# A two-layer block on eight cores: four instruction blocks of layer 1 joined into one, with its copies and splits reordered, and layer 2's own-row squares summed earlier

## What was changed

The three block boundaries within layer 1 go, so that one block holds what four held; in the places where the boundary gave the order, explicit waits stand instead. In the chunked mixer the copy of the turned keys and the masked copy of the scores come ahead of a split of a weight slab. The turn of the mixer's output and the first `ga` gate slab move behind the attention's first scores `z(0)`. In the output mix, the products of the two early slabs, the rounding of the mix and the splits change places. In layer 2 the own rows' squares are summed ahead of the small slab, which is the second; their mean and scale come around the diagonals of all rows; the third slab's split goes ahead of the copy of the row of roots; and of the two pairs of idle matmuls one matmul stays. The diff is shown without the indentation that the joining changes.

```diff
...
                 pool_chain.step(pool, pool.memset(scT[:, :, :], 0.0))
+                state["scores_cleared"] = pool_chain.n
 
...
         gates_read = state["banks"]
-        with nc.Block(no_gpsimd_drain=True) as block:
             @block.sync
...
                         i = t * HH + h
+                        if i % 4 == 0:
+                            pe.wait_ge(bank_read, gates_read - (3 if i < HH else 1) + i // 4 % 2)
                         mm = pe.transpose(by4(0, 4)[:, i, :], fk[:, h * T + t * P:h * T + (t + 1) * P], ident[:, :])
                 mm.then_inc(ke_turned, 1)
+                pe.wait_ge(qk_turned, 5)
                 for t in range(NT):
...
                     gate_slab(pe, SIG_HG + i, GATE_BANKS[i])
-                pe.wait_ge(bank_read, gates_read + 4)
-                for t in range(NT):
-                    pe.wait_ge(o_scaled, t + 1)
-                    for h in range(HH):
-                        mm = pe.transpose(by4(4, 4)[:, h * 2 + t, :], hO[:, t * HH + h, :], ident[:, :])
-                mm.then_inc(o_turned, 1)
-                gate_slab(pe, SIG_GA, 0)
 
...
                 act.preload_act_table_set(SIGMOID_SET)
-                split_hi(act, SIG_HG + 1)
                 act.wait_ge(ke_turned, 1)
                 act.activation(keN, by4(0, 4), ACT.Copy).then_inc(keN_ready, 1)
+                split_hi(act, SIG_HG + 1)
                 for t in range(NT):
...
                 split_hi(act, SIG_GA + 1)
-                gate_copy(act, SIG_GA, 0)
 
...
             def _(dve):
-                split_lo(dve, SIG_HG + 1)
                 dve.wait_ge(sc_done, 1)
+                dve.wait_ge(pool_chain.sem, state["scores_cleared"])
                 dve.copy_predicated(scT[:, :, :], hmask[:, :].bitcast(U32).unsqueeze(1).to_broadcast([P, NT * HH, P]),
                                     by4(4, 4)).then_inc(scT_ready, 1)
+                split_lo(dve, SIG_HG + 1)
                 wide = lambda k, c: dec[:, k, :].rearrange("p (h c) -> p h c", c=4)[:, :, c:c + 1] \
...
                 for h in range(HH):
-                    dve.scalar_tensor_tensor(
+                    o = dve.scalar_tensor_tensor(
                         out=ohT[:, h, :], in0=psum[:, 4 + h // 2, (h % 2) * T:(h % 2 + 1) * T],
...
                         in1=proj[:, SIG_HG + h // 2, (h % 2) * T:(h % 2 + 1) * T], op0=ALU.mult, op1=ALU.mult)
+                o.then_inc(Sp_ready, 1)
                 split_lo(dve, SIG_GA + 1)
...
         out_split = sem("mixer_output_split")
-        with nc.Block(no_gpsimd_drain=True) as block:
             @block.sync
...
 
+                pe.wait_ge(o_copied, NT)
                 z(0)
+                pe.wait_ge(bank_read, gates_read - 1)
+                for t in range(NT):
+                    pe.wait_ge(o_scaled, t + 1)
+                    for h in range(HH):
+                        mm = pe.transpose(by4(4, 4)[:, h * 2 + t, :], hO[:, t * HH + h, :], ident[:, :])
+                mm.then_inc(o_turned, 1)
+                gate_slab(pe, SIG_GA, 1)
+                pe.wait_ge(Sp_ready, 4)
                 z(1)
...
                     r(g)
-                    if g >= 1:
                         pe.wait_ge(bank_read, gates_read + g)
...
                 act.preload_act_table_set(LN_EXP_SET)
+                act.wait_ge(ms_ready, NT)
                 logs(0)
+                gate_copy(act, SIG_GA, 1)
                 logs(1)
...
 
-        with nc.Block(no_gpsimd_drain=True) as block:
             @block.sync
...
             def _(pe):
+                pe.wait_ge(so_out, NGRP - 1)
                 project(pe, s_hg + N_EARLY_OUT, 4 - N_EARLY_OUT, turned_slab, src_b, read=out_banks)
                 pe.wait_ge(out_split, 3)
+                pe.wait_ge(bank_read, out_banks)
                 project(pe, s_sb, 4, turned_slab, src_in, before=4 - N_EARLY_OUT, read=out_banks)
 
+            def round_mix(act, i):
+
+                act.wait_ge(mix_ready, i + 1)
+                act.activation(flat(src_b[0], i), flat(mix, i), ACT.Copy).then_inc(mix_hi, 1)
+
             @block.scalar
...
                     split_hi(act, s + 1)
+                    if s > s_sb:
+                        round_mix(act, s - 1 - s_sb)
                     if s == s_hg + N_EARLY_OUT:
+                        act.wait_ge(so_out, NGRP)
                         split_os.hi(act)
...
                         act.activation(out_gates(2), out_gates(2), ACT.Sigmoid).then_inc(sig_ready, 1)
-                    if s >= s_sb:
-                        i = s - s_sb
-                        act.wait_ge(mix_ready, i + 1)
-                        act.activation(flat(src_b[0], i), flat(mix, i), ACT.Copy).then_inc(mix_hi, 1)
 
...
                         dve.wait_ge(sig_ready, 2)
+                    else:
                         for e in range(N_EARLY_OUT):
...
                                       ALU.mult).then_inc(bank_read, 1)
+                split_lo(dve, s_sb + 1)
                 for i in range(4):
-                    split_lo(dve, s_sb + i + 1)
                     dve.wait_ge(slab_used, s_sb + i + 1)
...
                     dve.sem_inc(bank_read, 1)
+                    split_lo(dve, s_sb + i + 2)
                     dve.wait_ge(mix_hi, i + 1)
...
             def _(pool):
+                pool.wait_ge(so_done, NGRP)
                 pool_chain.step(pool, pool.memset(all_ones[:, :], 1.0))
...
                     split_hi(act, s_wo + i + 1)
+                    if i == 0:
+                        round_mix(act, 3)
                     if i == 2:
...
 
-                split_lo(dve, s_wo + 1)
                 split_lo(dve, s_wo + 2)
...
                 mm.then_inc(slab_used, 1)
+                mix_norm.sum(pe, 6)
                 one(SL_SMALL, small_slab)
                 last_norm.spread(pe, all_ones[:, :], last_diag, 5)
-                mix_norm.sum(pe, 6)
-                keep_warm(pe, 2, 7)
                 mix_norm.turn(pe, 6)
-                keep_warm(pe, 2, 7)
+                keep_warm(pe, 1, 7)
                 one(SL_SW, turned_slab)
...
                 split_lo(dve, s_w2 + 1)
-                last_norm.diags(dve, last_diag)
                 mix_norm.mean(dve, 6)
-                last_norm.row(dve, last_row[:, :], 5)
+                last_norm.diags(dve, last_diag)
                 mix_norm.scale(dve)
                 split_lo(dve, s_w2 + 2)
+                last_norm.row(dve, last_row[:, :], 5)
                 mix_norm.gain(dve, 6)
```

More of the change, by code:

```diff
@@ L769, in build @@
[L769 to L774, removed]
@@ L775, in build @@
-        sq_ready, ms_ready = sem("hg_squares_ready"), sem("hg_square_sums_ready")
-        GATE_BANKS = (6, 7, 4, 5)
-        gates_read = state["banks"]
-        with nc.Block(no_gpsimd_drain=True) as block:
+            end_slabs(n_win)
+            keN = E1[:, :].rearrange("p (i d) -> p i d", d=HD)
+            hS = CUM[:, 0:HH * P].rearrange("p (h v) -> p h v", h=HH)
+            hSp2 = sb("hSp2", [P, D], ctx=hg)
+            hSp = [v.rearrange("p (h v) -> p h v", v=P) for v in
+                   (resets[:, 0:D], resets[:, D:2 * D], hSp2[:, :])]
@@ L779, in _ @@
+            sq_ready, ms_ready = sem("hg_squares_ready"), sem("hg_square_sums_ready")
+            GATE_BANKS = (6, 7, 4, 5)
+            gates_read = state["banks"]
             @block.sync
@@ L920, in build @@
[L920 to L937, removed]
@@ L938, in build @@
-        gates_read = state["banks"]
-        out_split = sem("mixer_output_split")
-        with nc.Block(no_gpsimd_drain=True) as block:
+            end_slabs(5)
+            hg.close()
+            sbx = ExitStack()
+            osT = sb("osT", [P, SH // 2, T], ctx=sbx)
+            to_line("src_b", sbx)
+            src_b = [sb(n, [P, KD, T], F32R, ctx=sbx) for n in ("inH2", "inL2")]
+            sbk = ExitStack()
+            sba = ExitStack()
+            C3 = 3 * P
+            NH_G, N_SETS = 2, 3
@@ L941, in _ @@
+            S_IDLE, N_EARLY_OUT = SIG_GA + 1, 2
+            assert S_IDLE + 1 + NGRP == n_win + N_GATES + N_EARLY_OUT
+            gates_read = state["banks"]
+            out_split = sem("mixer_output_split")
             @block.sync
@@ L1068, in _ @@
                         o.then_inc(out_split, 1)
[L1069 to L1098, removed]
@@ L1363, in build @@
-        A_ = {n: sem("na_" + n) for n in ("s_done", "c_done", "max_ready", "exp_ready", "scaled", "t_done",
-                                          "pT_ready", "o_done")}
-        hid_parts = kc2[:, 0, 0, :]
-        gV = lambda t, h: proj2[:, SL_GV + h // 2, t * 256 + (h % 2) * GV:t * 256 + (h % 2 + 1) * GV]
-        rows = lambda h: slice((h % 2) * GD, (h % 2 + 1) * GD)
-        group = lambda g: slice(g * ND, (g + 1) * ND)
-        two = lambda r, sl: proj2[r, sl, :].rearrange("p (a t) -> p a t", a=2)
@@ L1379, in build @@
-        SC_BANK, PTC_BANK = (7, 4), (2, 7)
-        c_scores = lambda g: psum[:, 2 + g, 448:448 + NCMP]
-        with nc.Block(no_gpsimd_drain=True) as block:
```

(201 more changed lines are left out.)

352 lines of the change are left out of this document (95 added, 257 removed).

## The program it belongs to

```python
def first_block(x, ...):                      # layer 1, x is [1, 256, 1024], f32
    proj = rms_norm(x, norm1_gain) @ w_in
    hq, hf, hi, hg, sq, sk, sv, ga, gb = split_cols(proj, IN_SPLITS)
    o_hg = rms_norm(hgrn2_mixer(hq, hf, hi, lower_bounds), hg_out_norm)   # chunks of 64
    y_hg = (o_hg * sigmoid(hg)) @ w_hg_out
    o_sb = stick_breaking(rms_norm(heads(sq)), rms_norm(heads(sk)), heads(sv))
    y_sb = o_sb @ w_sb_out
    x = x + (sigmoid(ga) * y_hg + sigmoid(gb) * y_sb) @ w_o
    gate, up = split_cols(rms_norm(x, norm2_gain) @ w_ffn_in, ...)
    return x + (silu(gate) * up) @ w_ffn_out

def second_block(x, mem, ...):                # layer 2
    hn = rms_norm(x, norm_mix)
    # one projection gives the parts of both mixers
    h = x + concat(gla_mixer(...), nsa_mixer(...)) @ w_out
    h = h + cross_attn(rms_norm(h, norm_xattn), rms_norm(mem, norm_mem), ...)
    h = h + peer_ffn(rms_norm(h, norm_ffn), ...)   # top 16 of 16384 experts for each of 8 heads
    return rms_norm(h, norm_final)
```

## Baseline

| | us |
|---|---|
| median of 3 runs | 763.86 |
| lowest to highest | 763.78 to 764.2 |
| the profiled execution's own time | 766.17 |
| its span on the slowest core (core 7) | 764.4 |
| spans of all cores | 758.8 to 764.4 |
| TensorE matmul busy | 701.4 (92%) |
| VectorE busy | 451.9 (59%) |
| ScalarE busy | 317.0 (41%) |
| mean granted clock, core 7 | 0.921 |

### Its profile

How to read it: one execution, slowest core, us unless ns; L and a number is a source line. 1 busy time by engine, 2 the same in 40 slices (tenths; PEclk the granted TensorE clock), 3 DMA queues, 4 the chain that set the end, 5 groups by cost and what they waited for, 6 DMA issues and landing times.

```text
span 764.4 us, 11212 instructions; the slowest of 8 cores (758.8 to 764.4 us)
## 1 busy us (share of the span) xinstructions
PE 701.4 (92%) x4796; PEld 569.7 (75%) x4796; DVE 451.9 (59%) x625; ACT 317.0 (41%) x377; POOL 85.6 (11%) x123
## 2 busy tenths in 40 slices
PE   8999999989999999999999999999999997169775
PEld 8898878879899999878888877888889674123221
DVE  4574787866578857765554554455647124766444
ACT  4355566334466666346444444433546112010000
POOL 1500006001000000000000000103120001514310
PEclk9999999999999999999999999999999999555555
DMA  8645555433333344447777986578876992799995
GB/s 266 185 164 184 196 176 209 165 111 111 111 111 111 111 167 165 165 165 238 254 261 246 286 281 213 200 246 243 297 238 222 329 336 107 217 334 337 340 334 205
DMA packets 24338, 165.03 MB, mean 216 GB/s; under 512 B 3165, under 2 KB 3717, under 8 KB 4832
## 3 DMA queue, kind: packets, MB, share of 16 engines
q1 hardware_dynamic: 18672, 128.05, 49.5%
q0 software_dynamic: 5600, 36.25, 14.4%
q10 hardware_dynamic: 16, 0.01, 0.0%
HBM read 164.16 MB, written 0.14 MB: 215 GB/s over the span
## 4 chain that ended last, share of the span: by engine, by line
PE 36%; DMA 12%; DVE 9%; ACT 4%; issue 2%; POOL 0%; ACTq 0%; DVEq 0%
PE psum L167 8%; PE psum L169 8%; PE psum L168 8%; DMA ring<-in_w_stream 5%; DMA own_late_h<-in_experts,expert 4%; DVE wL L163 3%; DMA own_late_l<-in_experts,expert 3%; ACT wH L155 3%; PE psum L1156 2%; PE psum L2406 2%; PE psum L2384 1%; PE psum L1164 1%; PE psum L1758 1%; PE psum L2179 0%; PE psum L2167 0%
## 5 line engine op out<-in xcount | busy, mean ns | idle before, releaser
L163 DVE TENSOR_TENSOR wL<-ring,wH 128x2048 fp32r<-128x2048 f32 x86 | 197.0, 2291 | 161.2 <-ACT wH L155 160.9
L155 ACT ACTIVATE wH<-ring 128x2048 fp32r<-128x2048 f32 x85 | 162.7, 1914 | 170.6 <-PE psum L169 124.8
L167 PE MATMUL psum<-wH,inH 128*128 128x512 f32 (+1 forms) x384 | 147.3, 384 | 1.0 <-DVE wL L163 0.9
L169 PE MATMUL psum<-wH,inL 128*128 128x512 f32 (+1 forms) x384 | 144.7, 377 | 0.0
L168 PE MATMUL psum<-wL,inH 128*128 128x512 f32 (+1 forms) x384 | 144.5, 376 | 0.0
L167 PE MATMUL psum<-inH,wH 128*128 128x256 f32 x360 | 103.5, 288 | 2.8 <-DVE wL L163 1.9
L168 PE MATMUL psum<-inL,wH 128*128 128x256 f32 x360 | 101.8, 283 | 0.0
L169 PE MATMUL psum<-inH,wL 128*128 128x256 f32 x360 | 101.8, 283 | 0.0
L167 PEld LDWEIGHTS psum<-wH,inH 128*128 128x128 f32 x384 | 72.3, 188 | 17.8 <-DVE wL L163 4.3
L169 PEld LDWEIGHTS psum<-wH,inL 128*128 128x128 f32 x384 | 72.3, 188 | 13.6
L168 PEld LDWEIGHTS psum<-wL,inH 128*128 128x128 f32 x384 | 72.4, 188 | 12.4
(11 more groups left out here) (504 smaller groups left out, 1022.2 us busy)
## 6 DMA issues: line engine op xcount, KB each, us to landing
ring<-in_w_stream SPq DMA_DIRECT2D x87, 1024.0 KB, 5.6
own_ring<-in_w_own SPq DMA_DIRECT2D x12, 1024.0 KB, 11.1
ring<-in_w_own SPq DMA_DIRECT2D x4, 1024.0 KB, 14.5
own_beside<-in_w_own SPq DMA_DIRECT2D x3, 1024.0 KB, 9.1
own_late_h<-in_w_own SPq DMA_DIRECT2D x3, 1024.0 KB, 10.0
w<-in_cmp_w POOLq DMA_DIRECT2D x2, 1024.0 KB, 12.1
x<-in_w_own SPq DMA_DIRECT2D x2, 1024.0 KB, 12.1
own_at_w<-in_w_own SPq DMA_DIRECT2D x2, 1024.0 KB, 7.9
```

The costliest lines, as they stand in the source:

```text
L155: act.activation(wH[:, slot, :], ring[:, slot, :], ACT.Copy).then_inc(hi_ready, 1)
L163: dve.tensor_tensor(wL[:, slot, :], ring[:, slot, :], wH[:, slot, :].bitcast(F32), ALU.subtract).then_inc(split_ready, 1)
L167: pe.matmul(out_, lhs[0], rhs[0], start=start, stop=False)
L169: return pe.matmul(out_, lhs[1], rhs[0], start=False, stop=stop)
```

## Expected

TensorE was taken to bound the kernel where the change acts, idle only in gaps of about a microsecond. Terms 2.3 + 1.2 + 2.0 + 2.4 = 7.9 us off 763.9 gave 756.0; likeliest 756.3, range 754.0 to 759.5 us.

## On the chip

The edit saved 1.0% of the run time.

| | before | after |
|---|---|---|
| median time, us | 763.78 (9 runs) | 755.2 (9 runs) |
| ratio to before, 95% interval | | 0.9897 [0.9879, 0.9916] |
| the profiled execution's own time, us | 766.17 | 753.85 |
| its span on the slowest core, us | 764.4 (core 7) | 752.0 (core 4) |

A forecast was written before the change was run, and what follows sets the result against it.

The forecast's parts named there:

- the first boundary: Layer 1, first block boundary: waits for block start (1.0 us) and keys' copy (1.0) go, masked scores 0.3; together 2.3 us.
- The gaps at the block boundaries: Layer 1: TensorE's waits for the starts of three blocks go, 1.0, 1.0 and 0.8 us.
- The mixer: Chunked mixer: keys' copy wait 1.0 us goes, masked scores 0.3, turn 0.7, against a new wait of 0.5 us.
- The splits' waits in the output mix: Output mix: 1.2 of the 1.4 us that matmuls wait for splits go.
- the third boundary: Boundary at the output mix: 0.8 us goes; with the splits' waits 2.0 us together.
- Layer 2: Third slab's split goes next, so its matmuls start at 547.54 us, not 549.96; 2.4 us gained.
- the landing of a slab: Layer 2's close-running weight loads: a slab that lands no sooner keeps its matmuls where they were; no size given.
- The sum: Whole kernel: terms 2.3 + 1.2 + 2.0 + 2.4 add to 7.9 us off 763.9, hence 756.0 us.
- The way to the slower side: Late VectorE splits hold TensorE at two moved places (2 x 2.9 us), layer 2's gain lost; about 766 us; slower 0.03.

## Looking back

### Why the prediction was right

The forecast was 756.3 us in a range from 754.0 to 759.5 us; measured were 755.2 us, against 763.78 us before. The main cause of the measured gain is that TensorE, which is busy nearly all the time through layer 1, no longer stands still in gaps of about a microsecond, and that what it gets back there moves everything behind it. On core 2 the matmuls are busy for 698.8 us in both kernels, while the span fell from 758.8 to 748.8 us. From the turn of the keys to the start of the experts' stage the change took 9.2 us off the cores' median stretch (490.0 to 480.8 us), and the first boundary, ahead of that, another 1.15 us. The new orders of copies and splits without the joining gave 5.4 us by the ratio; the joining on top of them gave the rest.

- **The gaps at the block boundaries.** The forecast counted 1.0, 1.0 and 0.8 us for the starts of three blocks. With the three boundaries put back and all orders as changed, each start showed a wait of 1.0 us again and the kernel took 758.3 us, 3.1 us more. Right.
- **The mixer.** The forecast let the wait for the turned keys' copy go (1.0 us), the wait for the masked scores shrink by 0.3 us, and the wait at the turn go (0.7 us), against a new wait of 0.5 us for the softplus. After the change the keys' wait is gone, the scores' wait is 0.5 us (0.9 before), and the new wait is 0.4 us. The stage from the keys' turn to the last attention scores fell from 109.8 to 107.3 us, by 2.5 us, the same as those terms with the second block's start (1.0 + 0.3 + 0.7 + 1.0 - 0.5).
- **The splits' waits in the output mix: the term that was mis-sized.** The forecast gave 0.8 us for the third boundary and 1.2 us for the splits' waits, 2.0 us together. From the last scores to layer 2's norm the change won 3.7 us (265.8 to 262.1). With the boundaries back the stage was 0.7 us longer, so that term was right. With only the mix's order put back it was 3.0 us longer, where the forecast had 1.2 us. It took this price from the matmuls' wait rows (1.4 us). The weight loads' rows for the same stretch had 2.2 us behind splits and 1.5 us without a named releaser; they were nearer.
- **Layer 2.** The forecast had the third slab's matmuls start 2.4 us sooner, and with the old order of layer 2's norm and split put back that stage is 2.4 us longer (20.3 to 22.7 us). The average span of the 8 cores rose by 2.2 us with it, the slowest core's time by only 1.1 us, with an interval wide enough for both. The forecast named the landing of a slab as what could take part of this back, and it does on some cores: on the slowest one the third slab came late, and TensorE waited 2.2 us for its split.
- **The sum.** The terms made 7.9 us; the stages gave about 9.8 us (1.15 + 2.5 + 3.7 + 2.4), the cores' average span fell by 9.3 us (759.0 to 749.7), and the time fell by 8.6 us by the medians or 7.9 us by the ratio. That the sum fits the ratio is partly luck: the mix gave 1.7 us more than forecast, and the slowest core, whose time counts, gained less than the average one. Late landings on some cores are a part of that. The rest was not isolated, since the experts' stage alone scatters by some 4 us among the cores.
- **The way to the slower side.** The forecast's rival had VectorE's splits hold TensorE for 2.9 us at two of the moved places and layer 2's gain lost, at about 766 us; its own terms give 764.2 us (763.9 - 5.5 + 5.8, where 5.5 us are its gains in layer 1). Neither hold came: between 130 and 330 us the longest wait after the change is 0.6 us, and that one was there before.
- **What the forecast took for granted** is that the terms add. They nearly do when one part is removed from the whole. By the average span of the cores the boundaries are worth 3.0 us, the mixer's order 2.5 us, the mix's 2.5 us and layer 2's 2.2 us, 10.2 us together beside 9.3 us for the whole. They do not from the other side. With the joining alone, every order left as it was, the time was the same within its interval (ratio 0.9978 to 1.0053), and cores 4 to 7 gained 1.3 us, less than half of what joining is worth with the new orders. The stages show why: the starts of the blocks are won, but the wait for the keys' copy grows from 1.0 to 1.9 us, the clock of some cores falls behind it, and the mix keeps its four waits. The new orders let the joined block pay in full.

### What to carry to other kernels

Where one engine is busy through a stage, price a gap by start to start of its instructions or by its weight loads' waits; the matmuls' own wait rows were 0.15 us short at a single gap and gave 2.2 us for a stretch that won 3.7 us. Taking a barrier away lets the bound engine arrive sooner, so look at once at what stands ahead of its next operand in the other engines' queues: a bulk split that may wait belongs behind a copy that is waited for. Here the orders alone were worth 5.4 us and the joining alone about 1.3 us, so set the orders first, then join, and test the two apart. Where the time is that of the slowest of several cores, read the average span of all of them as well: it showed 2.2 us for layer 2's part where the slowest core's time showed 1.1 us.

### What the runs showed of the hardware

- Where a wait stood among light matmuls, the granted clock fell on some cores and not on others. With the rest of the change kept and the mixer's weight split put back ahead of the two copies, TensorE waited 1.9 us for the keys' copy on all 8 cores. In windows of 4 us from 156 to 172 us the clock then fell on four of them: to 0.52, 0.50 and 0.70 on core 7 (0.50 is the 1.2 GHz level), to 0.84 and 0.73 on core 0, to 0.57 on core 3, and to 0.93 and 0.64 on core 4. On the other four it stayed at 1.00. The stretch from the keys' turn to the first attention scores took 45.5 us on core 7, 42.2 to 43.2 us on the other three and 41.8 us where the clock held. With the joining alone the wait was 1.9 us too, and the clock fell on four cores again (lowest window 0.64). In the kernel before, with a wait of 1.0 us for the keys' copy, and in the kernel after, with none for it, it was 1.00 on all cores from 150 to 180 us. The Trainium skill, page "TensorE: Matmul & The Clock Gate", section "What's actually happening", states two levels, 1.2 GHz when the engine has been idle and 2.4 GHz when it is busy; the traces agree with the two levels, with 0.50 in the slowest window and 1.00 in the undisturbed ones.
- The same was there in layer 2 before the change. In the stretch with the waits of 0.7 and 1.0 us around the own rows' diagonal, the clock of core 4 was 0.83 and 0.88 in two windows of 6 us, and that of core 5 was 0.72 in one. Their stage took 24.2 and 24.1 us, where cores at full clock took 22.6 to 22.8 us. After the change no core shows it there. Core 4 before (window, its length, busy us of PE, PEld, DVE, ACT and POOL, granted clock, DMA share, GB/s):

```profile
536.00:542.00 6.00, 6.00 (x53) 6.00 (x52) 2.77 (x3) 3.75 (x6) 2.00 (x2) 1.00 0.87 321
542.00:548.00 6.00, 4.23 (x27) 3.85 (x26) 4.29 (x8) 0.55 (x1) 0.65 (x2) 0.83 0.72 249
548.00:554.00 6.00, 6.00 (x46) 5.38 (x45) 4.53 (x7) 1.36 (x1) 0.00 (x0) 0.88 0.57 198
```

- The load of ScalarE's function table took 1.28 us each time, and on core 4 after the change the copy of the keys behind it began 0.01 us after its end (154.71 to 154.72 us). The Trainium skill, page "ScalarE: Activation LUTs", section "What ACT_TABLE_LOAD costs", states about 1283 ns for the load, with which the trace agrees, and about 1380 ns of draining with it, which this trace does not show; here the measurement decides.
